# The second norm of a hybrid encoder block summed and rooted in column form, with a new order of mixer roots, squares and outputs and of weight steps in the channel mixer

## The chip, the cores and the metric

The program runs on the 8 cores of one Trainium2 chip (two dies: cores 0 to 3 and cores 4 to 7), each core for its own 256 of 2048 tokens, without any exchange between cores. The metric is the device time of one execution in microseconds (us), that of the slowest core; the figure quoted is the median over several executions. The engines are called here as in the profile: PE (TensorE, with PEld for its weight loads), DVE (VectorE), ACT (ScalarE), POOL (GpSimd) and SP (SyncE, which issues nearly all DMAs).

## The reference, cut to what matters

One layer of a hybrid block: a mixer sub-layer (an S5 state-space part beside causal pooling) and a channel mixer (a gated MLP with a causal depthwise convolution on the gate branch), each behind an RMSNorm with a shift and a scale made from the conditioning vector `c`, and a last RMSNorm.

```python
def hybrid_layer(x, c, ...):
    mod = jax.nn.silu(c) @ w_ada + b_ada
    sh1, sc1, gt1, sh2, sc2, gt2 = jnp.split(mod, N_MOD, axis=-1)
    h = modulate(rms_norm(x, g_norm_mix), sh1, sc1)       # first norm
    z_in = h @ w_in                                       # u | p
    ...                                                   # S5, GLU, pooling
    x = x + gt1[:, None, :] * (mixed @ w_out)
    h = modulate(rms_norm(x, g_norm_ffn), sh2, sc2)       # second norm
    v, g = jnp.split(h @ w_up, 2, axis=-1)
    g = causal_dwconv(g, w_conv, b_conv)
    x = x + gt2[:, None, :] * ((jax.nn.silu(g) * v) @ w_down)
    return x                                              # final norm follows
```

Here D_MODEL is 1024, D_FF is 2816 (22 tiles of 128), and all data are float32.

## The kernel before, in words

Features lie on partitions and tokens on the free axis. A core computes its own 256 tokens, and two tokens ahead of them for the convolution, so 258 columns (`MT`). Because the state-space part runs over the whole past, the core first projects 2048 tokens in 16 tiles of 128 (`u_tile(n)` on PE, n = 0 to 15).

**Precision.** Every large matmul is three: an operand is split into a high part in fp32r (made by ACT: `x_high`, `unit_high`, `own_high`) and a low part (made by DVE: `x_low`, `unit_low`, `own_low`), and `three` issues high*high, high*low and low*high.

**The weight ring.** Weights come as 82 units of 128x1024 in the order of `unit_g`, `unit_v`, `unit_d`. Four buffers each hold the raw unit, its high and its low part; SP loads unit u as soon as `ring_lo` says that the low part of unit u - 4 is made. ACT and DVE may write a unit's parts once PE is done with the unit four before it (`used`).

**The first norm, tile by tile.** For tile n, ACT squares x in two halves (`squares`, L480), PE sums the squares with ones (`sum_rows`, L1404, which stands between the matmuls of tile n after its third k), ACT copies the row out (`rows_out`, L490), PE turns it into a column (`sum_column`, L1411). Four tiles make a window: DVE forms mean and reciprocal (`window_start`, L881 and L882), ACT takes the square root (`window_root`, L502), DVE refines it in four short steps (`window_end`, L887 to L891) and writes the window's tiles from PSUM into `u` (`u_out`, L965). PE's tile 6 waits for output 0 (`u_ev` 1), and `pool_in`, 96 matmuls on the core's own tokens behind tile 9, waits for output 5 (`u_ev` 6) and for both halves of the own tokens' low part (`hp_lo` 2, made by `own_low`, L982). Behind it DVE builds tables of powers (L1016 to L1024), which PE transposes (`flip_powers`, L1516) between the matmuls of tiles 10 to 15.

**The second norm.** The output projection has 8 steps m. DVE adds the residual (`x1`, L1286), ACT squares it (`sqb`, L719) and makes the high part of `h2` (L722), DVE the low part (L1278). `norm_sum(k)` (L1693) multiplies a 128x128 matrix of ones with the 258 columns of squares, so the sum stands on every partition, as a row of 258. `h2` is not normalized: the channel mixer's first products start at once, and the factor `norm` (128x258) is multiplied in afterwards, on the gate (L1311) and on the value (L1322). In between lie L881, L882, ACT's root behind its table load (L506), and L887 to L891, all on 128x258.

**The channel mixer.** For each of 22 tiles j PE computes gate and value (`up`, L1351 to L1353) and, one tile behind, the down projection (`down`, L1754); it starts `down(j)` when the low part of `unit_d(j)` and the hidden tile's low part (`hid_lo`, L1328) are there. DVE's order in tile j: gate times norm and convolution (L1311 to L1315), the unit of `before`, for j = 3 to 10 a `mod_tile`, the value (L1322), the hidden tile (L1326), its low part behind ACT's copy (L754), the units of `behind` and `last`.

The order of work on each engine is the order in which the program is written; nothing is scheduled.

Of the kernel before, what the change touches and what calls it, by code (L numbers as in the profile page):

```python
# [21 lines left out]
ALU = mybir.AluOpType  # L22
# [61 lines left out]
def unit_g(j):  # L84
    return U_FF + (0 if j == 0 else 3 * j - 1)


def unit_v(j):
    return unit_g(j) + 1


def unit_d(j):
    return U_FF + (3 * j + 4 if j < NF - 1 else 3 * NF - 1)


def ring_units(j):

    before = [unit_v(j + 1)] if 0 < j < NF - 1 else []
    behind = [unit_d(j)] if j < NF - 1 else []
    last = [unit_g(j + 2)] if j < NF - 2 else [unit_d(NF - 1)] if j == NF - 2 else []  # L100
    return before, behind, last


# [19 lines left out]
def build(nc, I):  # L123
# [5 lines left out]
    def at(name, kib, shape, dtype=F32):  # L129
        size = int(np.prod(shape[1:])) * (2 if dtype == BF16 else 4)  # L130
        assert kib * 1024 + size <= LIMIT, name
        return nc.alloc_sbuf_tensor_at(name, list(shape), dtype, offset=base + int(kib * 1024))
# [102 lines left out]
    al = [at(f"hid_l{i}", 109.75 + i, [P, OWN], F32R) for i in range(2)]  # L235
    ga = [at(f"gate_n{i}", 111.75 + 1.0625 * i, [P, MT]) for i in range(2)]
    va = [at(f"value_n{i}", 113.875 + 1.0625 * i, [P, OWN]) for i in range(2)]
    ties = [at(f"ties{i}", 116.0625 + i / 16, [P, 6]) for i in range(2)]
    conv_sum, halo_off = at("conv_sum", 116.25, [P, NF]), at("halo_off", 116.5, [P, HALO])
    tiny = at("tiny", 116, [P, 8])  # L240
# [227 lines left out]
    def _(act):  # L468
# [27 lines left out]
        def window_root(i):  # L496
            c = slice(*WINDOW[i])
            half_root(stat[:, 3, c], stat[:, 2, c], ROOT_OF[i])
# [5 lines left out]
        def load_table(f, i):  # L504

            A.activation(tiny[:, i:i + 1], ones[:, 0:1], f)  # L506
# [100 lines left out]
        for n in range(2, NTILE):  # L607
            if n not in (5, 9):
                x_high(n)
            if n == 5:  # L610
                window_root(0)
            if n == 7:
                half_root(orow[3][:], orow[2][:], OWN_ROOT)
            if n == 9:
                squares(n)
                window_root(1)
            if n == 13:
                window_root(2)
            if n == 15:
                window_root(3)  # L620
            if n != 9:
                squares(n)
            if n == 4:
                part_rows(0)
            if n == 5:
                bias_out()
            if n == 6:
                own_rows()
            if n == 10:
                for m in range(4):  # L630
                    pool_out(m)
            if n == 8:
                own_scaled(range(4))
                own_high(0)
            for r in ROUNDS.get(n - 1, ()):
                e_copy(r)
            rows_out(n)
            if n == 4:
                part_columns(0)
                x_high(5)  # L640
                bias_row()
                power_tables()
                weight_tables()
            if n == 5:
                own_squares()
            if n == 7:
                unit_high(0)
                unit_high(1)
            if n == 8:
                x_high(9)  # L650
                own_scaled(range(4, KD))
                own_high(1)
                unit_high(2)
                unit_high(3)
        last_sums()
# [71 lines left out]
                act.wait_ge(part_out, 4)  # L727
                A.copy(h2h[:, :, MT:], b2[:].unsqueeze(2).to_broadcast([P, KD, 2])).then_inc(h_hi, 1)
        load_table(ACT.Sqrt, 0)
        half_root(row[3][:, 0:MT], row[2][:, 0:MT], 7)  # L730
        load_table(ACT.Silu, 1)
        act.wait_ge(ld_c, 48)
        A.activation(csl2[:], csl2[:], ACT.Silu).then_inc(c_ready, 1)

        for j in range(NF):
            before, behind, last = ring_units(j)
            t, g, v = ties[j % 2], ps[j % 2], ps[2 + j % 2]
            act.wait_ge(up_g, j + 1)
            A.activation(t[:, 0:1], g[:, MT:MT + 1], ACT.Identity, scale=conv_sum[:, j:j + 1], bias=col("conv", 3 * NF + j))
            for i in range(HALO):  # L740
                last_tie = A.mul(t[:, 2 + i:3 + i], g[:, MT:MT + 1], halo_off[:, i:i + 1])
            last_tie.then_inc(tie_r, 1)
            for u in before:
                unit_high(u)
            act.wait_ge(conv_r, j + 1)
            if j >= 2:
                act.wait_ge(hid_f, j - 1)
            A.activation(sg[j % 2][:], cv[j % 2][:], ACT.Silu).then_inc(silu_r, 1)  # L748
            act.wait_ge(up_v, j + 1)
            A.copy(t[:, 1:2], v[:, OWN:OWN + 1]).then_inc(tie_r, 1)  # L750
            act.wait_ge(hid_f, j + 1)
            if j >= 2:
                act.wait_ge(down_mm, j - 1)
            A.copy(ah[j % 2][:], hf[j % 2][:]).then_inc(hid_hi, 1)  # L754
            for u in behind + last:
                unit_high(u)
        load_table(ACT.Sqrt, 2)
        for k in range(KD):
            act.wait_ge(fin_r, k + 1)
# [91 lines left out]
    def _(dve):  # L851
# [273 lines left out]
        unit_low(1)  # L1125
        own_low(0)
        x_low(9)
        unit_low(2)
        own_low(1)
        unit_low(3)  # L1130
        window_start(4, 8)
        dve.wait_ge(tab_ready, 2)
        dve.wait_ge(ld_b, 32)
        in_step(0)
        in_step(1)
        window_end(4, 8, 3)
        u_out(4)
        u_out(5)
        u_out(6)
        u_out(7)  # L1140
        for i in range(2, 5):
# [152 lines left out]

        dve.wait_ge(n_mm, KD)
        norm = row[3][:, 0:MT]
        rstd_start(ps[4][:, 0:MT], row[1][:, 0:MT], row[2][:, 0:MT])
        unit_low(U_OUT + 4 + KD - 1)
        rstd_end(norm, row[1][:, 0:MT], row[0][:, 0:MT], 7)
        L(TT(norm[:, 0:HALO], norm[:, 0:HALO], col("tok_valid", PW - HALO, HALO), ALU.mult))  # L1300

        for j in range(NF):
            c, g, v = cv[j % 2][:], ps[j % 2], ps[2 + j % 2]
            a, t = ga[j % 2], ties[j % 2]
            before, behind, last = ring_units(j)

            dve.wait_ge(up_g, j + 1)
            if j >= 2:
                dve.wait_ge(silu_r, j - 1)
            dve.wait_ge(tie_r, 2 * j + 1)  # L1310
            L(TT(a[:], g[:, 0:MT], norm, ALU.mult))  # L1311
            L(TT(a[:, 0:HALO], a[:, 0:HALO], t[:, 2:2 + HALO], ALU.add))
            L(TS(c, a[:, 0:OWN], col("conv", j), t[:, 0:1], ALU.mult, ALU.add))
            L(STT(c, a[:, 1:1 + OWN], col("conv", NF + j), c, ALU.mult, ALU.add))
            STT(c, a[:, 2:2 + OWN], col("conv", 2 * NF + j), c, ALU.mult, ALU.add).then_inc(conv_r, 1)  # L1315
            for u in before:
                unit_low(u)
            if 3 <= j < 3 + KD:
                mod_tile(3 * KD + j - 3)
            dve.wait_ge(up_v, j + 1)  # L1320
            dve.wait_ge(tie_r, 2 * j + 2)
            L(TT(va[j % 2][:], v[:, 0:OWN], norm[:, HALO:], ALU.mult))  # L1322
            dve.wait_ge(silu_r, j + 1)
            if j >= 2:
                dve.wait_ge(hid_lo, j - 1)
            STT(hf[j % 2][:], va[j % 2][:], t[:, 1:2], sg[j % 2][:], ALU.add, ALU.mult).then_inc(hid_f, 1)  # L1326
            dve.wait_ge(hid_hi, j + 1)
            TT(al[j % 2][:], hf[j % 2][:], ah[j % 2][:].bitcast(F32), ALU.subtract).then_inc(hid_lo, 1)  # L1328
            for u in behind + last:
                unit_low(u)  # L1330
        mod_out(3)

        for k in range(KD):
# [14 lines left out]
    def _(pe):  # L1348
# [341 lines left out]

        def norm_sum(k):
            pe.wait_ge(x1_sq, k + 1)
            T.matmul(ps[4][:, 0:MT], ones[:], sqb[k % 2][:], start=k == 0, stop=k == KD - 1, skip_group_check=True).then_inc(n_mm, 1)  # L1693

        pe.wait_ge(mix_lo, KS)
        for m in range(AHEAD):
# [38 lines left out]
        def first_gate():  # L1735

            pe.wait_ge(*lo_of(unit_g(0)))
            pe.wait_ge(h_lo, KD)
            for k in range(KD - 1):
                up_part(0, 0, k)  # L1740
                if k == 2:
                    norm_sum(KD - 1)
            pe.wait_ge(h_lo, KD + 1)
            up_part(0, 0, KD - 1).then_inc(up_g, 1)

        def down(j):
            u = unit_d(j)
# [11 lines left out]
                last.then_inc(down_mm, 1)  # L1759

        first_gate()
        up(0, (1,))
        up(1)
        down(0)
        for j in range(2, NF):
# [8 lines left out]
                                start=k == 0 and i == 0, stop=k == KD - 1, skip_group_check=True)  # L1774
        last.then_inc(f_mm, 1)
        for i in range(OWN // P):
            pe.wait_ge(diag_r, i + 1)
            T.matmul(ps[0][:, i * P:(i + 1) * P], ones[:], f_diag[:, i], start=True, stop=True).then_inc(f_mm, 1)

    ctx.close()  # L1780
# [70 lines left out]
```

## Time and profile before

| | |
|---|---|
| median of 3 executions | 529.01 us (528.58 to 530.9) |
| the profiled execution | 532.14 us |
| span of its slowest core (core 3) | 530.6 us, so 1.5 us lie around it |
| spans of all cores | 521.6 to 530.6 us |
| busy, core 3: PE / DVE / ACT / POOL | 478.6 / 372.5 / 233.4 / 42.7 us |
| one unit's high part (ACT, L529) / low part (DVE, L1030) | 1.046 / 1.226 us, 82 of each |

How to read it: PE is busy for 90% of the span, but a busy PE is only one that has matmuls in its pipeline. What a change is worth has to be read from the stretch in which it stands. A row of a table of stretches gives the stretch in us from the start of the span, busy us and number of instructions of PE, PEld, DVE, ACT and POOL, then the granted clock of TensorE as a share of 2.4 GHz, the DMA share and GB/s. A row of waits gives who waited for whom, us in total, times, and the longest. A row of a timeline gives start, duration, engine, line, operation, and in brackets the idle time before it and what ended it.

### The profile page before, as it was taken

How to read it: one execution, taken by the hardware profiler on the slowest of the kernel's cores; microseconds unless marked ns; L12 is line 12 of the kernel's file. 1: busy time of each engine (PE TensorE's matmuls, PEld its weight loads, DVE VectorE, ACT ScalarE, POOL GpSimd, SP SyncE). 2: the span in 40 equal slices, each digit the busy share in tenths (PEclk: the TensorE clock that was granted, in tenths of full speed). 3: DMA queues.
4: the chain of work that ended last, by engine and by line, in shares of the span. 5: the costliest groups of instructions: out<-in, count | busy, mean ns of one | idle time of the engine just before them, and what ended most of it. 6: DMA issues, size and time to landing. Idle time of an engine off the chain costs nothing.

```text
span 530.6 us, 10581 instructions; the slowest of 8 cores (521.6 to 530.6 us)
## 1 busy us (share of the span) xinstructions
PE 478.6 (90%) x3510; PEld 414.6 (78%) x3510; DVE 372.5 (70%) x782; ACT 233.4 (44%) x453; POOL 42.7 (8%) x80
## 2 busy tenths in 40 slices
PE   3599979869997897898979997999999999999993
PEld 0266647659866795487767997999999999999993
DVE  4887347798599798356164577778878777777763
ACT  1362284811553505136244555445344454545353
POOL 2000000000000195435000000000000000000000
PEclk9989999979899999798879999888888989898985
DMA  7997432310420556369996233675765556454402
GB/s 216 335 309 259 133 104 60 116 42 22 115 63 2 133 148 201 103 165 325 337 338 230 98 112 119 223 254 166 271 200 202 181 174 202 166 183 146 142 1 81
DMA packets 28870, 88.52 MB, mean 167 GB/s; under 512 B 6864, under 2 KB 8016, under 8 KB 28304
## 3 DMA queue, kind: packets, MB, share of 16 engines
q1 hardware_dynamic: 26160, 86.72, 51.0%
q10 hardware_dynamic: 2656, 1.12, 0.8%
q8 instruction: 29, 0.48, 0.4%
q14 instruction: 25, 0.20, 0.2%
HBM read 83.50 MB, written 1.05 MB: 159 GB/s over the span
## 4 chain that ended last, share of the span: by engine, by line
PE 71%; DVE 11%; issue 6%; DMA 5%; ACT 4%; SPq 1%; DVEq 1%; ACTq 0%
PE bank L1754 13%; PE bank L1351 11%; PE bank L1353 10%; PE bank L1352 10%; PE bank L1457 4%; PE bank L1458 4%; DMA w_raw<-units 3%; PE bank L1464 3%; PE bank L1553 3%; PE bank L1404 1%; PE bank L1361 1%; PE bank L1582 1%; PE bank L1586 1%; ACT w_h L529 1%; PE bank L1516 1%
## 5 line engine op out<-in xcount | busy, mean ns | idle before, releaser
L1030 DVE TENSOR_TENSOR w_l<-w_raw,w_h 128x1024 fp32r<-128x1024 f32 x82 | 98.9, 1226 | 33.1 <-ACT w_h L529 33.0
L1351 PE MATMUL bank<-h_h,w_h 128*128 128x260 f32 (+1 forms) x352 | 104.7, 297 | 0.3 <-DVE h_l L1278 0.3
L1353 PE MATMUL bank<-h_h,w_l 128*128 128x260 f32 (+1 forms) x352 | 104.5, 297 | 0.0
L1352 PE MATMUL bank<-h_l,w_h 128*128 128x260 f32 (+1 forms) x352 | 104.3, 296 | 0.0
L529 ACT CAST w_h<-w_raw 128x1024 fp32r<-128x1024 f32 x82 | 83.6, 1046 | 27.1 <-PE bank L1353 16.2
L1351 PEld LDWEIGHTS bank<-h_h,w_h 128*128 128x128 f32 x352 | 73.5, 209 | 0.7 <-issue 0.6
L1352 PEld LDWEIGHTS bank<-h_l,w_h 128*128 128x128 f32 x352 | 73.5, 209 | 0.0
L1353 PEld LDWEIGHTS bank<-h_h,w_l 128*128 128x128 f32 x352 | 73.5, 209 | 0.0
L1754 PE MATMUL bank<-hid_h,w_h 128*128 128x256 f32 x176 | 52.8, 300 | 2.9 <-DVE w_l L1030 2.9
L1457 PE MATMUL bank<-wu_h,x_h 128*128 128x512 f32 x120 | 52.6, 438 | 0.2
L1754 PE MATMUL bank<-hid_l,w_h 128*128 128x256 f32 x176 | 52.6, 299 | 0.0
L1754 PE MATMUL bank<-hid_h,w_l 128*128 128x256 f32 x176 | 52.5, 298 | 0.0
L1458 PE MATMUL bank<-wu_l,x_h 128*128 128x512 f32 x120 | 47.9, 399 | 0.0
L1754 PEld LDWEIGHTS bank<-hid_h,w_h 128*128 128x128 f32 x176 | 37.4, 212 | 3.2 <-issue 3.0
L1754 PEld LDWEIGHTS bank<-hid_h,w_l 128*128 128x128 f32 x176 | 37.4, 213 | 0.0
L1754 PEld LDWEIGHTS bank<-hid_l,w_h 128*128 128x128 f32 x176 | 37.4, 213 | 0.0
L748 ACT ACTIVATE silu<-conv 128x256 f32<-128x256 f32 x22 | 9.2, 418 | 51.3 <-DVE conv L1315 51.3
L1464 PE MATMUL bank<-wu_h,x_l 128*128 128x512 f32 x120 | 31.7, 400 | 0.0
L1457 PEld LDWEIGHTS bank<-wu_h,x_h 128*128 128x128 f32 x120 | 23.1, 192 | 9.4 <-issue 6.2
L754 ACT CAST hid_h<-hid_f 128x256 fp32r<-128x256 f32 x22 | 8.9, 407 | 47.2 <-DVE hid_f L1326 47.2
L1464 PEld LDWEIGHTS bank<-wu_h,x_l 128*128 128x128 f32 x120 | 22.3, 191 | 5.2 <-issue 0.8
L939 DVE TENSOR_TENSOR x_l<-x_raw,x_h 128x1024 fp32r<-128x1024 f32 x16 | 19.6, 1222 | 9.0 <-ACT x_h L473 8.3
(324 smaller groups left out, 935.3 us busy)
## 6 DMA issues: line engine op xcount, KB each, us to landing
w_raw<-units SPq DMA_DIRECT2D x82, 512.0 KB, 4.3
mod_raw<-w_adr SPq DMA_DIRECT2D x24, 512.0 KB, 11.3
ada<-w_adr SPq DMA_DIRECT2D x16, 512.0 KB, 11.3
x_raw<-xu SPq DMA_DIRECT2D x16, 512.0 KB, 4.5
mod_raw<-w_ada SPq DMA_DIRECT2D x8, 512.0 KB, 4.8
x_own<-xo SPq DMA_DIRECT2D x2, 1120.0 KB, 12.5
wu_raw<-wu SPq DMA_DIRECT2D x4, 512.0 KB, 17.1
it_swapped<-it SPq DMA_DIRECT2D x4, 512.0 KB, 7.2
```

The costliest lines, as they stand in the source:

```text
L529: A.copy(wh[u % NH][:], raw[u % NR][:]).then_inc(ring_hi, 1)
L748: A.activation(sg[j % 2][:], cv[j % 2][:], ACT.Silu).then_inc(silu_r, 1)
L939: TT(xl[n % 2][:], xraw[n % 2][:], xh[n % 2][:].bitcast(F32), ALU.subtract).then_inc(x_lo, 1)
L1030: TT(wl[u % NH][:], raw[u % NR][:], wh[u % NH][:].bitcast(F32), ALU.subtract).then_inc(ring_lo, 1)
L1351: T.matmul(out, sh, mh, start=first, stop=False)
L1352: T.matmul(out, sh, ml, start=False, stop=False)
L1353: return T.matmul(out, sl, mh, start=False, stop=last)
L1457: T.matmul(o, xh[n % 2][:, k], wuh[:, k], start=k == 0, stop=False)
L1458: T.matmul(o, xh[n % 2][:, k], wul[:, k], start=False, stop=False)
L1464: last = T.matmul(o, xl[n % 2][:, k], wuh[:, k], start=False, stop=k == KD - 1)
L1553: last = T.matmul(ps[r % 4][:, g % 4 * P:(g % 4 + 1) * P], ee[:, h, g, :], us[:, h, g, :], start=h == 0, stop=h == 1)
L1754: last = T.matmul(o, s[u % NH][:, ks], m[j % 2][:], start=j == 0 and k % 2 == 0 and n == 0, stop=j == NF - 1 and n == 2, skip_group_check= ...
```

## The change

The diff has four parts.

1. **First-norm orders** (ACT and DVE). The root of the first window is put behind the squares of tile 5. The squares of tile 9 follow the high part of tile 9's x, and the second window's root follows `own_high(1)`; both stood behind `unit_high(3)`. On DVE the second window and outputs 4 and 5 move from behind two steps of the input map (`in_step`) to the place ahead of `unit_low(2)`, `own_low(1)` and `unit_low(3)`.
2. **The second norm.** The sums become columns: for each k three matmuls with squares as the stationary operand and one column of ones as the moving one. Mean, reciprocal, root and refinement run on 128x3. Three diagonal matrices carry the result, and PE spreads them over all partitions with a matrix of ones, between the third and fourth k of the first value product. DVE then copies the 258 columns from PSUM.
3. **The order in the channel mixer.** `unit_d(j)` is split ahead of the hidden tile's high and low part instead of behind them, the last `unit_d` one tile later, `mod_tile` at the end of a tile instead of ahead of the value.
4. **The silu of `c`** (128x1024, L733) moves from ahead of the channel mixer's loop to the end of its second tile.

```diff
 def ring_units(j):
-    before = [unit_v(j + 1)] if 0 < j < NF - 1 else []
+    before = [unit_v(j + 1)] if 0 < j < NF - 1 else [unit_d(NF - 1)] if j == NF - 1 else []
...
-    last = [unit_g(j + 2)] if j < NF - 2 else [unit_d(NF - 1)] if j == NF - 2 else []
+    last = [unit_g(j + 2)] if j < NF - 2 else []
...
         for n in range(2, NTILE):
             if n not in (5, 9):
                 x_high(n)
-            if n == 5:
-                window_root(0)
             if n == 7:
                 half_root(orow[3][:], orow[2][:], OWN_ROOT)
-            if n == 9:
-                squares(n)
-                window_root(1)
...
             if n != 9:
                 squares(n)
+            if n == 5:
+                window_root(0)
...
             if n == 8:
                 x_high(9)
+                squares(9)
                 own_scaled(range(4, KD))
                 own_high(1)
+                window_root(1)
                 unit_high(2)
                 unit_high(3)
...
-        half_root(row[3][:, 0:MT], row[2][:, 0:MT], 7)
+        half_root(nrow[3][:], nrow[2][:], 7)
         load_table(ACT.Silu, 1)
-        act.wait_ge(ld_c, 48)
-        A.activation(csl2[:], csl2[:], ACT.Silu).then_inc(c_ready, 1)
...
+            for u in behind:
+                unit_high(u)
             act.wait_ge(hid_f, j + 1)
...
         x_low(9)
+        window_start(4, 8)
+        window_end(4, 8, 3)
+        u_out(4)
+        u_out(5)
         unit_low(2)
         own_low(1)
         unit_low(3)
-        window_start(4, 8)
...
+        dve.wait_ge(ring_lo, 4)
         in_step(0)
         in_step(1)
-        window_end(4, 8, 3)
-        u_out(4)
-        u_out(5)
         u_out(6)
...
-        rstd_start(ps[4][:, 0:MT], row[1][:, 0:MT], row[2][:, 0:MT])
+        rstd_steps(nrow[3][:], ps[4][:, 0:3], nrow[1][:], nrow[0][:], nrow[2][:], 7, whole=False)
+        for i, c in enumerate((slice(0, P), slice(0, P), slice(P - HALO, P))):
+            TS(n_diag[i][:], ident[:, c], nrow[3][:, i:i + 1], nrow[0][:, i:i + 1], ALU.mult, ALU.mult).then_inc(diag_r, 1)
         unit_low(U_OUT + 4 + KD - 1)
-        rstd_end(norm, row[1][:, 0:MT], row[0][:, 0:MT], 7)
+        dve.wait_ge(n_mm, KD + 3)
+        L(V.tensor_copy(norm, ps[5][:, 0:MT]))
...
-            T.matmul(ps[4][:, 0:MT], ones[:], sqb[k % 2][:], start=k == 0, stop=k == KD - 1, skip_group_check=True).then_inc(n_mm, 1)
+            for i, t in enumerate((0, P, MT - P)):
+                last = T.matmul(ps[4][:, i:i + 1], sqb[k % 2][:, t:t + P], ones[:, 0:1],
+                                start=k == 0 and i == 0, stop=k == KD - 1, skip_group_check=True)
+            last.then_inc(n_mm, 1)
+
+        def norm_spread():
+
+            for i in range(3):
+                pe.wait_ge(diag_r, i + 1)
+                T.matmul(ps[5][:, i * P:min(i * P + P, MT)], ones[:], n_diag[i][:], start=True, stop=True).then_inc(n_mm, 1)
...
-                if k == 2:
+                if k == 0:
                     norm_sum(KD - 1)
...
+                last = up_part(0, 1, k)
+                if k == 2:
+                    norm_spread()
```

ACT around tiles 8 and 9, before (`own_f` and `hp_h` are the core's own tokens, `sq_x` the squares, `stat` the window's root, `w_h` a unit's high part):

```order
L490 COPY sum_row_65<-bank 128x136
L473 CAST x_h_89<-x_raw_87 128x1024
L582 ACTIVATE own_f<-own_f,b_51,a_50 128x280 x4
L586 CAST hp_h<-own_f 128x1120
L529 CAST w_h_182<-w_raw_178 128x1024
L529 CAST w_h_183<-w_raw_179 128x1024
L480 ACTIVATE sq_x_67<-x_raw_87 128x512
L480 ACTIVATE sq_x_68<-x_raw_87 128x512
L502 ACTIVATE stat<-stat 128x4
```

The same place with the change:

```order
L492 COPY sum_row_65<-bank 128x136
L475 CAST x_h_89<-x_raw_87 128x1024
L482 ACTIVATE sq_x_67<-x_raw_87 128x512
L482 ACTIVATE sq_x_68<-x_raw_87 128x512
L584 ACTIVATE own_f<-own_f,b_51,a_50 128x280 x4
L588 CAST hp_h<-own_f 128x1120
L504 ACTIVATE stat<-stat 128x4
L531 CAST w_h_182<-w_raw_178 128x1024
L531 CAST w_h_183<-w_raw_179 128x1024
```

The squares moved ahead of `own_f`, and the root moved ahead of both units.

DVE at the same time, before (`hp_l` is the own tokens' low part, `it` the input map):

```order
L939 TENSOR_TENSOR x_l_91<-x_raw_87,x_h_89 128x1024
L1030 TENSOR_TENSOR w_l_186<-w_raw_178,w_h_182 128x1024
L982 TENSOR_TENSOR hp_l<-own_f,hp_h 128x1120
L1030 TENSOR_TENSOR w_l_187<-w_raw_179,w_h_183 128x1024
L881 TENSOR_SCALAR stat<-sum_row_65 128x4
L882 RECIPROCAL stat<-stat 128x4
L1038 TENSOR_TENSOR it<-b_in_134,x_74 128x32x16
```

The same place with the change:

```order
L943 TENSOR_TENSOR x_l_91<-x_raw_87,x_h_89 128x1024
L885 TENSOR_SCALAR stat<-sum_row_65 128x4
L886 RECIPROCAL stat<-stat 128x4
L891 TENSOR_TENSOR stat<-stat 128x4
L892 TENSOR_TENSOR stat<-stat 128x4
L893 TENSOR_SCALAR stat<-stat 128x4
L895 TENSOR_TENSOR stat<-stat 128x4
L969 SCALAR_TENSOR_TENSOR u<-bank,stat,u_bias 128x32x16 x2
L1034 TENSOR_TENSOR w_l_186<-w_raw_178,w_h_182 128x1024
L986 TENSOR_TENSOR hp_l<-own_f,hp_h 128x1120
L1034 TENSOR_TENSOR w_l_187<-w_raw_179,w_h_183 128x1024
L1042 TENSOR_TENSOR it<-b_in_134,x_74 128x32x16
```

The whole second window and two outputs now stand ahead of the two units and of `hp_l`.

PE from the end of the output projection to the first gate product, before (`sq` are the squares of `x1`):

```order
L1353 MATMUL bank<-mix_h,w_l_187 128x258
L1693 MATMUL bank<-sq_207,ones 128x258
L1693 MATMUL bank<-sq_206,ones 128x258
L1351 MATMUL bank<-h_h,w_h_180 128x260
L1352 MATMUL bank<-h_l,w_h_180 128x260
L1353 MATMUL bank<-h_h,w_l_184 128x260
```

The same place with the change:

```order
L1363 MATMUL bank<-mix_h,w_l_187 128x258
L1704 MATMUL bank<-ones,sq_207 128x1 x3
L1704 MATMUL bank<-ones,sq_206 128x1 x3
L1361 MATMUL bank<-h_h,w_h_180 128x260
L1362 MATMUL bank<-h_l,w_h_180 128x260
L1363 MATMUL bank<-h_h,w_l_184 128x260
L1704 MATMUL bank<-ones,sq_207 128x1 x3
```

Each sum is three matmuls of one column where it was one of 258 columns, and the eighth follows the first k of the gate product instead of the third.

## Rows read from the trace of the kernel before

**Rows 1.** Stretches of core 3 from the output projection on:

```profile
274.40:308.20 33.80, 33.57 (x249) 28.93 (x249) 17.60 (x29) 15.83 (x29) 0.00 (x0) 0.95 0.54 189
308.20:323.20 15.00, 12.15 (x98) 11.91 (x98) 10.15 (x19) 9.07 (x21) 0.00 (x0) 1.00 0.17 58
333.00:415.00 82.00, 82.00 (x617) 82.00 (x616) 65.58 (x111) 34.66 (x75) 0.00 (x0) 0.81 0.65 224
423.40:517.20 93.80, 93.80 (x727) 93.68 (x725) 68.33 (x117) 45.94 (x96) 0.00 (x0) 0.86 0.44 147
```

**Rows 2.** Stretches of core 3 and of core 5 (last two rows):

```profile
129.70:144.70 15.00, 15.00 (x93) 11.86 (x92) 8.10 (x14) 6.97 (x14) 0.00 (x0) 0.81 0.44 108
...
334.00:420.00 86.00, 79.95 (x649) 78.45 (x648) 68.84 (x116) 38.37 (x82) 0.00 (x0) 0.99 0.61 211
129.70:144.70 15.00, 15.00 (x105) 12.00 (x105) 11.16 (x19) 7.44 (x15) 0.00 (x0) 1.00 0.52 110
```

**Rows 3.** Waits in the loop, core 4 and core 5 (last row):

```profile
PE bank L1754 <- DVE w_l L1030: 9.0, 9, 2.9
...
PE bank L1754 <- DVE hid_l L1328: 3.0, 1, 3.0
```

**Rows 4.** Waits of core 3 between 69 and 116 us:

```profile
PE bank L1404 <- ACT sq_x L480: 5.3, 2, 3.0
PE bank L1351 <- DVE u L965: 4.2, 1, 4.2
```

**Rows 5.** Timeline of ACT, core 3, around tiles 8 and 9:

```profile
98.55 2.16 ACT L582 ACTIVATE own_f<-own_f,b,a 128x280 f32<-128x280 f32 x4
103.72 1.15 ACT L480 ACTIVATE sq_x<-x_raw 128x512 f32<-128x512 f32 x2
```

**Rows 6.** Timeline of DVE, core 3, at the same time:

```profile
102.97 1.23 DVE L1030 TENSOR_TENSOR w_l<-w_raw,w_h 128x1024 fp32r<-128x1024 f32 x1 [2.88 <-ACT w_h L529]
104.11 1.32 DVE L982 TENSOR_TENSOR hp_l<-own_f,hp_h 128x1120 fp32r<-128x1120 f32 x1
112.87 2.73 DVE L965 SCALAR_TENSOR_TENSOR u<-bank,stat,u_bias 128x512 f32<-128x512 f32 x4 [0.17 <-DVE stat L891]
115.52 0.68 DVE L1038 TENSOR_TENSOR it<-b_in,x 128x512 f32<-128x512 f32 x1
```

**Rows 7.** Waits of DVE, core 3, 130 to 145 us, then timeline:

```profile
DVE x_l L939 <- ACT x_h L473: 4.2, 2, 2.2
DVE t_buf L1016 <- PE bank L1516: 2.7, 3, 1.0
...
144.36 0.62 DVE L1016 TENSOR_TENSOR t_buf<-tbase,lc 128x448 f32<-128x448 f32 x1 [1.02 <-PE bank L1516]
```

**Rows 8.** Stretches of core 3 behind the pool input:

```profile
114.50:121.00 6.50, 6.46 (x29) 6.50 (x30) 6.50 (x12) 0.40 (x1) 0.00 (x0) 0.53 0.01 4
145.00:181.00 36.00, 32.32 (x218) 24.65 (x217) 34.33 (x68) 16.77 (x40) 0.00 (x0) 1.00 0.17 48
```

**Rows 9.** Timeline of PE, core 3: norm sum, first down, one-column sums:

```profile
303.64 0.60 PE L1693 MATMUL bank<-sq,ones 128*128 128x258 f32 x2
303.88 0.47 PE L1351 MATMUL bank<-mix_h,w_h 128*128 128x258 f32 x1
304.19 0.28 PE L1352 MATMUL bank<-mix_l,w_h 128*128 128x258 f32 x1
...
323.25 0.36 PE L1754 MATMUL bank<-hid_h,w_h 128*128 128x256 f32 x1 [2.86 <-DVE w_l L1030]
...
517.09 2.96 PE L1773 MATMUL bank<-ones,final_sq 128*128 128x1 f32 x26
```

**Rows 10.** Timeline of ACT, then of DVE in the final norm, core 3:

```profile
308.98 1.28 ACT L506 ACT_TABLE_LOAD   x1
310.28 0.20 ACT L506 ACTIVATE tiny<-ones 128x1 f32<-128x1 f32 x1
...
523.08 0.60 DVE L1341 TENSOR_SCALAR final_diag<-ident,final_row,final_row 128x128 f32<-128x128 f32 x2
```

More of the change, by code:

```diff
@@ L237, in build @@
     va = [at(f"value_n{i}", 113.875 + 1.0625 * i, [P, OWN]) for i in range(2)]
+    n_diag = [at("norm_diag0", 63.75, [P, P]), at("norm_diag1", 64.25, [P, P]), at("norm_diag2", 64.8125, [P, HALO])]
+    nrow = [at(f"norm_column{i}", 65.875 + i / 32, [P, 3]) for i in range(4)]
     ties = [at(f"ties{i}", 116.0625 + i / 16, [P, 6]) for i in range(2)]
@@ L754, in _ @@
             A.copy(ah[j % 2][:], hf[j % 2][:]).then_inc(hid_hi, 1)
-            for u in behind + last:
+            for u in last:
                 unit_high(u)
+            if j == 1:
+                act.wait_ge(ld_c, 48)
+                A.activation(csl2[:], csl2[:], ACT.Silu).then_inc(c_ready, 1)
         load_table(ACT.Sqrt, 2)
@@ L1317, in _ @@
                 unit_low(u)
-            if 3 <= j < 3 + KD:
-                mod_tile(3 * KD + j - 3)
             dve.wait_ge(up_v, j + 1)
@@ L1326, in _ @@
             STT(hf[j % 2][:], va[j % 2][:], t[:, 1:2], sg[j % 2][:], ALU.add, ALU.mult).then_inc(hid_f, 1)
+            for u in behind:
+                unit_low(u)
             dve.wait_ge(hid_hi, j + 1)
             TT(al[j % 2][:], hf[j % 2][:], ah[j % 2][:].bitcast(F32), ALU.subtract).then_inc(hid_lo, 1)
-            for u in behind + last:
+            for u in last:
                 unit_low(u)
+            if 3 <= j < 3 + KD:
+                mod_tile(3 * KD + j - 3)
         mod_out(3)
@@ L1744, in first_gate @@
             up_part(0, 0, KD - 1).then_inc(up_g, 1)
+            pe.wait_ge(*lo_of(unit_v(0)))
+            for k in range(KD):
+                last = up_part(0, 1, k)
+                if k == 2:
+                    norm_spread()
+            last.then_inc(up_v, 1)
         def down(j):
@@ L1761, in _ @@
         first_gate()
-        up(0, (1,))
         up(1)
@@ L1776, in _ @@
         for i in range(OWN // P):
-            pe.wait_ge(diag_r, i + 1)
+            pe.wait_ge(diag_r, i + 4)
             T.matmul(ps[0][:, i * P:(i + 1) * P], ones[:], f_diag[:, i], start=True, stop=True).then_inc(f_mm, 1)
```

## The prediction

> **What bounds the kernel now.** I read the stretches first, then the waits inside them, then the timelines of the places that the diff touches. From the output projection on PE sets the pace: it is busy for 33.57 of 33.80 us, and in the loop for all of 82.00 and 93.80 us [rows 1]. In between, while the second norm is made, it is busy for 12.15 of 15.00 us; the missing 2.86 us are one wait, of the first down product for the low part of its unit [rows 9]. In the loop the cores differ. Core 3, the slowest, has a granted clock of 0.81 to 0.86 and no wait; core 5 has 0.99 and a busy PE for only 79.95 of 86.00 us [rows 1, 2]. The missing time there is PE waiting for DVE's low part of a unit: 9.0 us in nine waits on core 4, the first of them the 2.86 us just named; core 5 adds 3.0 us for the last hidden tile [rows 3]. So the slowest core loses in the loop through its clock, the others through waits, and only the others can gain there.
>
> Earlier, between 69 and 116 us, PE waits for ACT's squares (5.3 us, in tiles 5 and 9) and for output 5 (4.2 us) before the pool input [rows 4]. Behind it DVE waits 4.2 us for ACT's x and 2.7 us for PE's transposes, until 144.36 us [rows 7]; both are late because the pool input was late. From 145 to 181 us DVE is busy for 34.33 of 36.00 us [rows 8], so what DVE has gained by then is kept.
>
> **Part 1, the first-norm orders (core 3).** The root of the first window falls behind two squares, which take 1.15 us as a pair [rows 5]. DVE's refinement, its outputs 0 to 3 and, through output 0, PE's tile 6 come later by that: I take 1.0 (0 if PE's own work hid it, 1.2 at most). PE's wait for the squares of tile 5 shrinks, but tile 6 gives that back. Everything up to tile 9 is then 1.0 later.
>
> At tile 9 the order pays. The squares go from 103.72 us to where `own_f` starts, 98.55 us [rows 5]; PE's second wait for squares goes. DVE ended `x_low(9)` at 102.97 - 2.88 = 100.09 us and waited 2.88 us for ACT's unit [rows 6]. Now it starts the second window there and waits for the root, which ACT reaches behind squares (1.15) and `own_f` (2.16) and the high part that follow x: a wait as long as the old one. Up to the third input step DVE has the same work as before in another order. So that step, at 115.52 us before, starts 1.0 later, near 116.5. Counting back from it: two outputs (2 x 0.66 from 2.73 for four), eight steps of 0.60 (0.68 each, overlapping), and a low part of 1.23 lie behind `own_low(1)`, and it ends near 116.5 - 1.3 - 4.8 - 1.2 = 109.2 us; output 5 is older. PE took its first pool matmul at 112.87 + 2 x 0.66, plus a wake-up, 114.5 us; now at 109.3. That is 5.2 us earlier, and the pause before it is under 1 us instead of 4.2. Behind the old pause the clock stood near its lower level, 0.53, and 29 matmuls took 6.50 us [rows 8], half the pace of the upper level; without it PE is some 3 us further still when the pool input ends.
>
> Then DVE is late, not PE. From 115.52 to 144.36 us it had 28.84 - 4.2 - 2.7 = 21.9 us of work. Starting at 116.5 it can be at the same table step at 138.4 us, 6.0 earlier. Against that, PE now reaches the first transposes and waits there for DVE's first table, for about 5 us by the same counting. If a slow stretch like that of rows 8 follows this pause, PE's next transposes lose half of 6.5 us, and the gain falls to 2.7. Nothing excludes either; I take the middle, 4.4. ACT's and SP's queues take the same order: the loads of the input map wait for `own_f`, now 1.0 + 1.15 later, but the input steps that need them stand behind `own_low(1)` and another unit now, and start later as well.
>
> **Part 2, the second norm.** A sum of 258 columns holds PE for 0.55 us from its first matmul to the second ordinary one behind it, less 0.12 for the ordinary one: 0.43 us [rows 9]. The column form issues six passes (three matmuls, two passes each, as the row form shows x2 for one). Its like is the final norm: 26 passes in 2.96 us, 0.11 each [rows 9], so 0.67, and 0.24 more for each sum. The projection has PE busy throughout, so five sums add 1.2 us before the last output; two more stand at its very end, where PE has its 0.23 us of idle time [rows 1] in a wait for squares, and I take them as hidden there. The eighth adds 0.24, and the spread, again six passes, 0.67 (1.3 if a 128-column pass cost what a 258-column pass does). PE does 1.2 + 0.24 + 0.67 = 2.1 us more ahead of the first down product.
>
> What does the wait do? The sums end near 310.5 us. ACT's table load starts 1.2 later than at 308.98 and is through 1.30 us after its start [rows 10], so the root runs at 311.5. Three short refinements and three diagonals (two take 0.60 [rows 10]) end near 313.5, and PE reaches the spread at 308.2 + 1.2 + 24 x 0.12 + 0.67 + 9 x 0.12 = 314.0 (0.12 for a matmul, by core 5's 649 in 79.95 us [rows 2]): no wait. The Trainium skill's page "ScalarE: Activation LUTs", section "What ACT_TABLE_LOAD costs", counts a drain of about 1.38 us to each load, 2.66 in all. By that the root would come 1.4 later, PE would wait 0.9 at the spread, and part 2 would gain nothing; the trace has ACT's next instruction 1.30 us behind the start of the load [rows 10], so the sum goes without it. DVE copies the norm at 315.0 and starts the gate near its old time. Then the unit is split during ACT's copy instead of behind it, and the hidden tile is ready near 321.5 us. PE comes only at 323.25 - 2.86 + 2.1 = 322.5. So the wait of 2.86 us goes, and PE's added 2.1 us take its place: a gain of 0.8. Its bounds are 2.8, if the passes hide behind their neighbours, and a loss of 1, if a pass costs twice as much.
>
> **Parts 3 and 4, the loop.** Core 3's PE has no wait there to lose, so the earlier unit and the later `mod_tile` give nothing; ACT's silu of `c` (1 us) falls into an engine busy for half the time. The last unit now stands between convolution and value of tile 21: 1.2 us on the chain to the last down product, of which DVE's wait for ACT's silu hides a part. On core 3 that chain and PE arrive together, so I take 0.4 lost (0 to 1.2). On core 5 the same tile waited for two units and PE for 3.0 us [rows 3]; there it gains.
>
> **The sum.** 4.4 + 0.8 - 0.4 = 4.8 us on core 3: span 530.6 to 525.8, the profiled execution 532.14 to 527.3. The median of before is 529.01, 3.1 below its profiled execution; less 4.8 it is 524.2.
>
> **The rivals.**
> - *Another core decides.* On core 5 DVE was busy for 11.16 of the 15.00 us in which core 3's was for 8.10 [rows 2]: 3.1 us less idle time to win. Part 1 is then worth 6.0 - 3.1 = 2.9, or nothing after a slow stretch; 1.5, with 0.8 - 0.4, gives 527.1. For it: a median 3 us below the profiled execution. Against it: cores of that kind gain in the loop too.
> - *The loop's waits decide.* If the slowest core in most executions is one with waits, it loses the other 6.1 of core 4's 9.0 us and some 2 of the last 3.0: 1.5 + 0.8 + 6.1 + 2 = 10.4, 518.6 us. Against it: the lower clock of core 3.
> - *The clock takes it all, slower than before.* A PE with fewer pauses may be granted 0.81 where it had 1.00. At 0.81 617 matmuls take 82.00 us, 0.133 each [rows 1], at 0.99 649 take 79.95, 0.123 [rows 2]. So a us of work at the upper level costs between 0.08 more, by these, and 0.23, by the clock itself; I take 0.11, near the rows. The projection (33.8 us at 0.95) and a quarter of the last stretch (25 us; 0.86 lies so far between 0.81 and 1.00) still run mostly at the upper level on core 3 [rows 1]; all at 0.81 is 59 x 0.11 = 6.5 us, more than the gain of 4.8: 527.3 + 6.5 = 534. It decides from 4.8 / 0.11 = 44 us more at 0.81. The page "TensorE: Matmul & The Clock Gate", section "Seeing it yourself", of the Trainium skill has such a limit, 13/16, for a whole die when three of its cores run dense matmuls. By that rule cores 4 to 7 would fall to it with their waits gone; the trace agrees for core 3, and not for core 5, at 0.99 with PE busy for 93% [rows 2].
> - *The second norm does nothing or costs:* 1 us lost instead of 0.8 won, 526.0; inside the range.
>
> **How the numbers follow.** The likeliest, core 3's sum, has 0.45 and its own range 521.5 to 526.3. Another core 0.24, the waits 0.19, the clock 0.07, others 0.05. Leaving out the far ends of the waits and the clock, the range is 518.5 to 528.5. A measurement of this kernel can tell about 0.5%, 2.6 us, from no change. Faster (below 526.4) is the likeliest, the waits and a part of the first rival: 0.70. Same is the rest of that rival and a clock that takes half: 0.22. Slower 0.08.
>
> **What would show it.** The first pool matmul should come some 5 us earlier, without a slow stretch behind it, and DVE should have no idle time of 6.9 us before its tables; I am wrong there if PE waits long at the first transposes and DVE then waits as long as before. `norm_sum` should show 48 passes of 0.11 us, the first gate product should start 1.2 us later relative to the projection's start, and PE should not wait before the first down product. In the loop of cores 4 to 7 the waits for a unit's low part should be gone, and their clock tells whether it took the place.

## The result and the profile after

The changed kernel takes 515.14 us (median of 4, 513.97 to 515.39) where the kernel before takes 529.45 beside it: a ratio of 0.9723, 95% interval 0.9695 to 0.9750. It is faster by 14.3 us, and the prediction said 4.8. 515.14 lies below the whole predicted range of 518.5 to 528.5.

One thing has to be known to read this: the execution of before whose profile the prediction used had a lowered clock on cores 0 to 3 (0.90 to 0.92 on the mean), while medians and ratios below are over executions without one, in `base` all with 0.944 to 0.966 on every core. So I compare with a profile of that kind, called `base` here.

First the changed kernel's slowest core, core 2. The stretches answer to [rows 1]: projection, second norm, and two of the loop.

```profile
272.10:307.90 35.80, 35.80 (x277) 31.90 (x277) 17.36 (x29) 15.61 (x28) 0.00 (x0) 0.93 0.53 191
307.90:322.90 15.00, 15.00 (x127) 14.95 (x127) 10.54 (x26) 8.74 (x20) 0.00 (x0) 1.00 0.20 67
333.00:415.00 82.00, 82.00 (x689) 82.00 (x688) 72.49 (x122) 42.58 (x88) 0.00 (x0) 1.00 0.71 238
415.00:499.80 84.80, 83.88 (x702) 83.70 (x701) 63.60 (x110) 41.98 (x88) 0.00 (x0) 1.00 0.45 149
```

In the second norm PE is busy for 15.00 of 15.00 us, where it was for 12.15. In the 82 us of the loop it does 689 matmuls where core 3 did 617, with the same 82.00 us busy: the clock is 1.00 instead of 0.81. The last stretch lacks 0.92 us, which is the loop's only wait (all of PE's waits of core 2 from 300 to 502 us):

```profile
PE bank L1779 <- DVE hid_l L1336: 0.9, 1, 0.9
```

The same waits of `base`, core 0, which answer to [rows 3]:

```profile
PE bank L1754 <- DVE w_l L1030: 8.6, 8, 2.9
PE bank L1754 <- DVE hid_l L1328: 3.0, 1, 3.0
```

`base`'s cores all have waits of this size, and no stretch near 0.81: all eight stand at 1.00 from 330 to 490 us, as do those of the changed kernel. From its own trace each kernel's stages come out as follows (medians over the eight cores, us):

| from - to | base | after |
|---|---|---|
| first matmul on x - first pool matmul | 90.9 | 84.3 |
| first matmul on x - last matmul on x | 155.4 | 153.2 |
| first projection matmul - first gate matmul | 34.2 | 35.1 |
| first gate matmul - first down matmul | 15.0 | 13.0 |
| first - last down matmul | 191.6 | 178.9 |

So 12.7 us of the gain lie in the channel mixer's loop, to which the prediction gave a loss of 0.4.

### The profile page after: what moved, and what is told of

It is laid out like the page before. It is cut to its first block, busy times and chain, and to the rows that moved or that the text cites. A ratio compares the mean times of both kernels' runs of the same rounds, so it can differ in the third digit from the quotient of the medians.

```text
span 513.8 us, 10665 instructions; the slowest of 8 cores (504.1 to 513.8 us)
## 1 busy us (share of the span) xinstructions
PE 462.1 (90%) x3548; PEld 399.9 (78%) x3548; DVE 369.7 (72%) x785; ACT 234.6 (46%) x453; POOL 43.0 (8%) x80
## 4 chain that ended last, share of the span: by engine, by line
PE 68%; DVE 14%; issue 7%; DMA 5%; ACT 4%; SPq 1%; DVEq 1%; ACTq 0%
PE bank L1779 12%; PE bank L1361 10%; PE bank L1363 10%; PE bank L1362 10%; PE bank L1467 4%; DMA w_raw<-units 3%; PE bank L1468 3%; PE bank L1474 3%; PE bank L1563 3%; PE bank L1371 1%; PE bank L1592 1%; PE bank L1414 1%; PE bank L1596 1%; PE bank L1704 1%; PE bank L1526 1%
## 5 line engine op out<-in xcount | busy, mean ns | idle before, releaser
L1361 PE MATMUL bank<-h_h,w_h 128*128 128x260 f32 (+1 forms) x352 | 99.6, 283 | 0.0
L1363 PE MATMUL bank<-h_h,w_l 128*128 128x260 f32 (+1 forms) x352 | 99.5, 283 | 0.0
L1362 PE MATMUL bank<-h_l,w_h 128*128 128x260 f32 (+1 forms) x352 | 98.8, 281 | 0.0
L1361 PEld LDWEIGHTS bank<-h_h,w_h 128*128 128x128 f32 x352 | 66.3, 188 | 0.0
L1362 PEld LDWEIGHTS bank<-h_l,w_h 128*128 128x128 f32 x352 | 66.3, 188 | 0.0
L1363 PEld LDWEIGHTS bank<-h_h,w_l 128*128 128x128 f32 x352 | 66.1, 188 | 0.0
L1779 PEld LDWEIGHTS bank<-hid_h,w_h 128*128 128x128 f32 x176 | 33.8, 192 | 1.1 <-issue 1.1
L1779 PEld LDWEIGHTS bank<-hid_h,w_l 128*128 128x128 f32 x176 | 33.7, 192 | 0.0
L1779 PEld LDWEIGHTS bank<-hid_l,w_h 128*128 128x128 f32 x176 | 33.7, 191 | 0.0
L1468 PEld LDWEIGHTS bank<-wu_l,x_h 128*128 128x128 f32 x120 | 23.1, 192 | 3.5 <-issue 0.2
```

The source lines that it names most:

```text
L1361: T.matmul(out, sh, mh, start=first, stop=False)
L1362: T.matmul(out, sh, ml, start=False, stop=False)
L1363: return T.matmul(out, sl, mh, start=False, stop=last)
L1468: T.matmul(o, xh[n % 2][:, k], wul[:, k], start=False, stop=False)
L1779: last = T.matmul(o, s[u % NH][:, ks], m[j % 2][:], start=j == 0 and k % 2 == 0 and n == 0, stop=j == NF - 1 and n == 2, skip_group_check= ...
```

## The experiments

Two theories stood against each other at first. **P**: the old order of the loop calls the clock of 0.81. **D**: 0.81 belongs to the execution, and the order costs waits alone. Later, for PE's waits in the loop: **M**, they come from the place of `mod_tile`; **O**, from the place of `unit_d(j)` behind the hidden tile; and **X**, they come from an exchange between DVE and ACT which takes longer than PE's own work.

**1. The kernel before, again** (`base`, no edit).

> The kernel before, unchanged, for its clock core by core over several executions: 527 to 531 us. Theory P (the order of the loop calls the clock of 0.81): in most executions at least one die has a mean granted clock near 0.90 to 0.92, and its loop, first to last down product, takes 192 to 195 us. Theory D (0.81 belongs to the chip or the execution, not to the kernel): the dies stand near 0.95 here as in the changed kernel, and the 192 us of the loop are waits alone.

Measured: 529.6 us (9 executions), ratio 1.0006 (0.9987 to 1.0025). In the profiled one both dies stand near 0.95:

```profile
die 0 (median of its cores): 524.7 us, clock 0.952
die 1 (median of its cores): 525.1 us, clock 0.949
```

The loop takes 191.5 to 192.4 us on every core. In the first profile it took 192.0 on cores 0 and 1 (lowered clock), 193.7 and 195 on cores 3 and 2, and 191.3 to 192.3 on the other die. P is out: this order runs without 0.81 in nine executions of ten, and is no faster for it.

**2. The loop's order taken back alone** (`undo_loop`; the changed kernel with parts 3 and 4 undone, shown here for `unit_d` on DVE):

```diff
-            for u in behind:
-                unit_low(u)
             dve.wait_ge(hid_hi, j + 1)
             TT(al[j % 2][:], ...).then_inc(hid_lo, 1)
-            for u in last:
+            for u in behind + last:
                 unit_low(u)
```

> Only the loop's order is taken back (parts 3 and 4); first-norm orders and the second norm in columns stay. Theory P: waits for the low part of unit_d come back on cores at the upper level, 0.81 on at least one die in most executions, the loop takes 190 to 193 us instead of 179 on every core, 527 to 529 us in all. Theory D: no 0.81, 6 us of waits and 3 us for the last hidden tile come back, 523 to 525 us. My recorded prediction for this part, 0.4 us, would give 515.

Measured: 526.5 us, ratio 0.9960 (0.9944 to 0.9975). No core is at 0.81, and PE has nine waits for a unit's low part again, 7.3 us, and 2.8 for the last hidden tile (core 4). D foretold 523 to 525: right in kind, but the loss is some 2 us larger. Parts 1 and 2 by themselves are worth 0.4%, 2 us, here.

**3. The loop's order alone, on the kernel before** (`only_loop`).

> The kernel before with the loop's order alone (parts 3 and 4). Theory P: no 0.81 from 340 us on, the loop takes 179 to 180 us plus nothing, the wait of 2.9 us before the first down product stays; 515.1 + 2.2 for the first norm + 0.9 for the second = 518 us. Theory D: a die still shows 0.81 in some executions and these take 525 us or more.

Measured: 515.0 us, ratio 0.9728 (0.9696 to 0.9760): the whole gain. The wait before the first down product is 1.2 us, not 2.9, though the second norm is in row form: I had expected it to stay. `unit_d(0)`, too, had stood behind the hidden tile. As D foretold, the lowered clock came with the new order too: one of this run's four executions took 530.5 us, with cores 4 to 7 at 0.89 to 0.94.

**4. The second norm taken back** (`undo_second`).

> Only the second norm is taken back to the row form; its wait of 2.9 us before the first down product returns. If only the loop's own waits matter: 515.1 + 0.9 = 516 us, no 0.81. If one pause of PE is enough to call the clock of 0.81 (rival), a stretch at 0.81 starts some 10 us behind it, near 330 us, on most cores, and costs 2 us or more: 518 to 522 us.

Measured: 513.8 us, ratio 0.9714 (0.9677 to 0.9751). The wait before the first down product is 1.2 us, not the 2.9 that I expected, and there is no stretch at 0.81. Nor is there a loss: with the new loop order the column form is worth nothing that can be measured.

**5. `mod_tile` back ahead of the value** (`undo_mod`).

```diff
             for u in before:
                 unit_low(u)
+            if 3 <= j < 3 + KD:
+                mod_tile(3 * KD + j - 3)
             dve.wait_ge(up_v, j + 1)
```

> The changed kernel with mod_tile back ahead of the value of tiles 3 to 10. Theory M (mod_tile's place makes the eight short waits of before): eight waits of 0.85 us return, 515.1 + 6.8 = 522 us. Theory O (the unit's place makes them: the low part of unit_d stood behind a hidden tile that waits for ACT): no wait returns, 515 to 516 us.

Measured: 514.2 us, ratio 0.9723 (0.9700 to 0.9747), no wait returns. The place of `mod_tile` does nothing.

**6. `unit_d(j)` back behind the hidden tile** (`undo_behind`; the diff of run 2 and its like on ACT, and no other).

> The changed kernel with the low and the high part of unit_d(j) back behind the hidden tile; the last unit_d stays in tile 21 and mod_tile at the end of its tile. Theory M: no short waits, 515 to 516 us. Theory O: the eight short waits of 0.85 us return, or more of them, and unit_d(0) is late again by 0.7 us: 522 to 523 us.

Measured: 526.2 us, ratio 0.9949 (0.9927 to 0.9970). The waits are back (PE, core 2):

```profile
PE bank L1775 <- DVE w_l L1032: 7.1, 9, 0.9
...
PE bank L1775 <- DVE hid_l L1332: 2.0, 1, 2.0
```

O holds, and M is out. The time is 3 us above what I expected.

**7. The last `unit_d` back at the end of tile 20** (`undo_last`).

```diff
-    last = [unit_g(j + 2)] if j < NF - 2 else []
+    last = [unit_g(j + 2)] if j < NF - 2 else [unit_d(NF - 1)] if j == NF - 2 else []
```

> The changed kernel with the last unit_d back at the end of tile 20. If this place alone made the wait of 3.0 us before the last down product: 3.0 us there instead of 0.9 and a stretch at 0.5 behind it, 515.1 + 2.1 + 1.7 = 519 us. If unit_d(20)'s place made it: the wait stays near 0.9, or goes, 514 to 515.5 us.

Measured: 515.9 us, ratio 0.9750 (0.9729 to 0.9772), not to be told from the changed kernel. The wait before the last down product is 0.6 us, shorter than the 0.9 of the new place, and the loop takes 178.6 us instead of 178.9.

**8. One edit on the kernel before** (`only_behind`: `unit_d(j)` ahead of the hidden tile's parts, on ACT and DVE).

> The kernel before with one edit: unit_d(j) ahead of the hidden tile's high and low part on ACT and DVE. Theory O: the eight short waits go (6.8 us) and the first wait halves (1.7), the last one of 3.0 us stays or shrinks: 529.2 - 8.5 = 520.5 us, 516 if the last wait goes with its slow stretch. Theory M: only the first wait shrinks, 527 us.

Measured: 514.9 us, ratio 0.9734 (0.9707 to 0.9761). The eight changed lines of this edit give the change's whole gain, without part 1, 2 or 4. PE's waits are 1.4 us before the first down product and 0.6 before the last. The time is 5.6 us under the 520.5 that I put first; 516 stood for the case that the last wait goes, and it went.

**9. `mod_tile` made small in the kernel before** (`no_mod`), to test why the unit is late in eight tiles only.

```diff
-            STT(t, t, 1.0, csl2[:], ..., accum_out=modc[:, c:c + 1])
+            w = D if n < 3 * KD else 32
+            STT(t[:, 0:w], t[:, 0:w], 1.0, csl2[:, 0:w], ..., accum_out=modc[:, c:c + 1])
```

> The kernel before, with the eight mod_tile of the loop cut from 1024 columns to 32 (the last gate vector is then made from a part of its sum only). Theory X (before's loop is paced in tiles 3 to 10 by an exchange of DVE and ACT, 9.68 us round, of which mod_tile is 1.14): the round falls under PE's 8.61, the short waits go without any change of the order of units, 8 x 1.07 = 8.6 us: 529.2 - 8.6 = 520.6 us; the first wait (2.9) and the last (3.0) stay. Rival (the unit's low part is late there whatever DVE has beside it): 528 us or more.

Measured: 519.5 us, ratio 0.9827 (0.9806 to 0.9848). The short waits are gone with the order untouched, and the loop takes 182.3 us instead of 191.6; what stays are the first and the last (PE, core 4):

```profile
PE bank L1755 <- DVE w_l L1030: 2.9, 1, 2.9
PE bank L1755 <- DVE hid_l L1329: 2.3, 1, 2.3
```

**10. The first-norm orders taken back** (`undo_first`).

> The changed kernel without the first-norm orders. My recorded prediction for them, 4.4 us on core 3 and 1.5 on others, would give 516.6 to 519.5 us. By the runs so far (loop alone 515.3, loop and first norm 514.9) they are worth 0.5 us at most: 515 to 516 us.

Measured: 515.7 us, ratio 0.9747 (0.9726 to 0.9768), beside 0.9744 (0.9719 to 0.9769) for the changed kernel. The first-norm orders as a whole are worth nothing that these times can tell.

**11. What the runs point to** (`best`): on the kernel before, `unit_d(j)` moved, the silu of `c` moved, the first-norm orders but for the first root. This is the root's place in it:

```diff
+            if n == 5:
+                window_root(0)
             if n == 7:
                 half_root(orow[3][:], orow[2][:], OWN_ROOT)
...
                 squares(n)
-            if n == 5:
-                window_root(0)
```

> The kernel before with unit_d(j) ahead of the hidden tile, the later silu of c, and the first-norm orders but for the root of the first window, which stays ahead of the squares; the row form of the second norm, mod_tile and the last unit as before. If the root's place costs 1.0 us as I predicted, and the columns cost what PE's projection grows by: 513.5 to 514.3 us. If both are swallowed by later waits: 514.5 to 515.5, as the changed kernel.

Measured: 512.6 us, ratio 0.9695 (0.9675 to 0.9714). It is the fastest kernel of this study, with an interval just below that of the changed kernel in run 12; from run 4, which differs in the root, `mod_tile` and the last unit, it can't be told.

**12. The changed kernel again** (`after2`).

> The changed kernel again, to stand beside the other three on the same chip: 514 to 515.5 us by every theory.

Measured: 515.2 us, ratio 0.9744 (0.9719 to 0.9769).

## Why the prediction was wrong, step by step

**The loop (parts 3 and 4): the step that failed.** It is the sentence "Core 3's PE has no wait there to lose, so the earlier unit and the later `mod_tile` give nothing", and the use made of it: the gain of core 3, at its clock of 0.81, was taken off the median of 529.01 us. That median is of other executions, all faster than the profiled one. In those of `base` no core is held by its clock, all eight lose by waits, and there the new order takes 12.7 us off the loop. What it gives a core at 0.81 is not shown, as no profile of a new order has one.

Nor was the busy PE of core 3 a proof that PE set the pace. Here is one tile of `base`, core 0, from its DVE timeline, from one `unit_d` to the next:

```profile
388.30 2.36 DVE L1030 TENSOR_TENSOR w_l<-w_raw,w_h 128x1024 fp32r<-128x1024 f32 x2 [0.60 <-ACT w_h L529]
390.58 0.42 DVE L1311 TENSOR_TENSOR gate_n<-bank,row 128x258 f32<-128x258 f32 x1
...
394.02 1.22 DVE L1212 SCALAR_TENSOR_TENSOR mod_raw<-mod_raw,c_silu 128x1024 f32<-128x1024 f32 x1
...
395.82 0.49 DVE L1326 SCALAR_TENSOR_TENSOR hid_f<-value_n,ties,silu 128x256 f32<-128x256 f32 x1 [0.24 <-DVE value_n L1322]
396.96 0.43 DVE L1328 TENSOR_TENSOR hid_l<-hid_f,hid_h 128x256 fp32r<-128x256 f32 x1 [0.65 <-ACT hid_h L754]
397.99 2.36 DVE L1030 TENSOR_TENSOR w_l<-w_raw,w_h 128x1024 fp32r<-128x1024 f32 x2 [0.60 <-ACT w_h L529]
```

and ACT's side of the same moment:

```profile
396.45 0.41 ACT L754 CAST hid_h<-hid_f 128x256 fp32r<-128x256 f32 x1 [2.88 <-DVE hid_f L1326]
396.77 1.99 ACT L529 CAST w_h<-w_raw 128x1024 fp32r<-128x1024 f32 x2
```

The round is 397.99 - 388.30 = 9.69 us. DVE waits in it three times: 0.24 for itself, 0.65 for ACT's copy of the hidden tile, and 0.60 for the unit's high part, which ACT starts only behind that copy. None of the three is a wait for PE. PE needs 72 matmuls a tile, 8.61 us in the changed kernel, and waits for the rest. The same round stands in the profile that I predicted from (core 3, DVE):

```profile
356.27 0.48 DVE L1326 SCALAR_TENSOR_TENSOR hid_f<-value_n,ties,silu 128x256 f32<-128x256 f32 x1 [0.24 <-DVE value_n L1322]
357.40 0.42 DVE L1328 TENSOR_TENSOR hid_l<-hid_f,hid_h 128x256 fp32r<-128x256 f32 x1 [0.65 <-ACT hid_h L754]
...
365.94 0.48 DVE L1326 SCALAR_TENSOR_TENSOR hid_f<-value_n,ties,silu 128x256 f32<-128x256 f32 x1 [0.24 <-DVE value_n L1322]
```

From one hidden tile to the next are 9.67 us. And 72 of core 3's 0.133 us at 0.81 are 9.6 us: its PE was as slow as the round of DVE and ACT, so it showed no wait. I read "busy" as "sets the pace", and took the one price for the other.

The same tile in the changed kernel, core 2:

```profile
387.93 0.43 DVE L1319 TENSOR_TENSOR gate_n<-bank,row 128x258 f32<-128x258 f32 x1
...
392.03 0.48 DVE L1332 SCALAR_TENSOR_TENSOR hid_f<-value_n,ties,silu 128x256 f32<-128x256 f32 x1 [0.24 <-DVE value_n L1328]
392.44 1.22 DVE L1034 TENSOR_TENSOR w_l<-w_raw,w_h 128x1024 fp32r<-128x1024 f32 x1
393.57 0.42 DVE L1336 TENSOR_TENSOR hid_l<-hid_f,hid_h 128x256 fp32r<-128x256 f32 x1
394.20 1.23 DVE L1034 TENSOR_TENSOR w_l<-w_raw,w_h 128x1024 fp32r<-128x1024 f32 x1 [0.21 <-ACT w_h L531]
...
396.54 0.43 DVE L1319 TENSOR_TENSOR gate_n<-bank,row 128x258 f32<-128x258 f32 x1
```

`unit_d` now fills the time in which ACT copies the hidden tile: 0.65 is gone, 0.60 is 0.21, and the round is 396.54 - 387.93 = 8.61, PE's own time. With a small `mod_tile` (`no_mod`, core 2) the old order comes to 396.21 - 387.57 = 8.64 with its waits in place, which is theory X:

```profile
387.57 0.48 DVE L1327 SCALAR_TENSOR_TENSOR hid_f<-value_n,ties,silu 128x256 f32<-128x256 f32 x1 [0.24 <-DVE value_n L1323]
388.70 0.43 DVE L1329 TENSOR_TENSOR hid_l<-hid_f,hid_h 128x256 fp32r<-128x256 f32 x1 [0.65 <-ACT hid_h L754]
...
396.21 0.48 DVE L1327 SCALAR_TENSOR_TENSOR hid_f<-value_n,ties,silu 128x256 f32<-128x256 f32 x1 [0.24 <-DVE value_n L1323]
```

**The rival that came true was priced too low.** "The loop's waits decide" stood at 518.6 us with a chance of 0.19, with 6.1 + 2 = 8.1 us for the loop. The loop gained 12.7. The start times of the first down matmul of each tile on `base`, core 0, show where the rest lies. Tiles slowed by a short wait come up to 1.1 us late each, where the wait shows 0.85 (it is counted from the end of a matmul of 0.28 us, while the next could have started 0.12 behind the start of the last): 7.3 us and 0.3 in other tiles. The first tile takes 1.4 us too long, although its wait lies ahead of it, and the last one 3.6, of which the wait itself explains 3.0 - 0.9 = 2.1. In both, PE is slow behind a pause of 2.86 and of 3.00 us (stretches of core 0; PE alone):

```profile
323.70:327.10 3.40, 3.01 (x14) 0.50 0.56 190
327.10:330.50 3.40, 3.40 (x30) 0.99 0.32 123
511.50:514.90 3.40, 3.40 (x17) 0.50 0.00 0
```

14 matmuls stand where the next stretch has 30. 7.3 + 0.3 + 1.4 + 3.6 = 12.6.

The 1.4 is no cost of its own, though. On cores 3 and 6 of `base` the clock stays at 1.00 behind the same pause and the first tile takes 8.7 us, but one or two more tiles are slowed by a short wait. The first 20 tiles together take 181.2 to 181.5 us on all eight cores, with the slow stretch or without, and 172.1 in the changed kernel: the round of DVE and ACT decides. So I sized its waits at 6.1 us where they cost 9.1, and the last tile at 2 where it cost 3.6 or more. I had asked what a slow stretch costs for the pool input, and not for that last wait.

**Part 1, the first-norm orders: 4.4 predicted, 1 to 2 in the traces, none to be told in the time.** The head of the step held: the first pool matmul comes 84.3 us behind the first matmul on x, where it came 90.9 in `base` and 90.2 in run 10, so about 6 us earlier (5.2 predicted), the squares of tile 9 and output 5 no longer hold PE, and the slow stretch behind the pool input is gone. Two things ate it. DVE had less idle time to win than on core 3, whose 8.10 busy us of 15.00 [rows 2] were seen at the lowered clock. DVE's waits of `base`, core 0, from 105 to 150 us:

```profile
DVE x_l L939 <- ACT x_h L473: 4.1, 2, 2.1
DVE w_l L1030 <- ACT w_h L529: 2.9, 1, 2.9
DVE t_buf L1016 <- PE bank L1516: 0.9, 2, 0.6
```

and of the changed kernel, core 2:

```profile
DVE stat L891 <- ACT stat L504: 2.7, 1, 2.7
DVE x_l L943 <- ACT x_h L475: 1.7, 1, 1.7
DVE t_buf L1020 <- PE bank L1526: 1.4, 2, 0.9
```

7.9 us became 5.8. The wait for the root took the place of the one for the unit, as foretold. And PE, now early, waits for DVE's first table, and its clock falls with that pause, which I had as one end of the bound (PE's timeline, then a stretch, core 2):

```profile
132.63 1.09 PE L1526 MATMUL bank<-ident,t_buf 128*128 128x128 f32 x4 [4.32 <-DVE t_buf L1028]
...
130.30:137.10 6.80, 4.46 (x13) 3.62 (x14) 6.59 (x12) 0.84 (x2) 0.00 (x0) 0.50 0.12 26
```

The last matmul on x comes at 153.2 us, 2.2 earlier than in `base` and 0.9 earlier than in run 10: at the lower end of 2.7 that I had, or under it, and not the 4.4 that I took. Over all traces it comes at 152.2 to 153.7 us with these orders (eight traces) and at 153.6 to 155.4 without (five, the first profile aside). That the time of run 10 shows none of it decides little, as its interval and that of the changed kernel reach 1.1 and 1.3 us either way. The price of the moved root, 1.0 us, is not seen. In `best`, where the root stays ahead of the squares, PE waits 3.0 us for the squares of tile 5; in the changed kernel it waits 1.6 for them and then 1.0 to 2.6 for output 0. But a core starts tile 6 at 53.6 to 55.7 us behind the first matmul on x in the changed kernel and at 53.4 to 55.8 in `best`, and the pool input at 82.6 to 85.1 and 82.3 to 84.7.

**Part 2, the second norm: 0.8 predicted, and a cover missed.** The column sums are 48 passes 0.11 us apart, as foretold, and lengthen the projection by 0.9 to 1.2 us (33.9 or 34.2 to 35.1; 1.2 predicted), and the way to the first down product shortens by 15.0 - 13.0 = 2.0 us, the 2.86 less 0.24 and 0.67 of the prediction. PE does not wait for the spread either (busy 15.00 of 15.00 us), and ACT's next instruction begins 1.30 us behind the start of the table load, as before. The drain of the Trainium skill's page "ScalarE: Activation LUTs", section "What ACT_TABLE_LOAD costs", which would have made 0.9 us of waiting there, is not seen. So the sum came out near the 0.8, but it was not the columns' own: the earlier unit, which I counted in it, belongs to part 3, and part 3 alone takes 1.7 of these 2.0 us, as runs 3 and 4 have 13.3 us in row form. (The columns alone take 1.2, by the 13.8 us of run 2.) In the company of part 3 the columns gain 0.3 and cost about 1. I had costed each part against the kernel before alone.

**The last unit** cost 0.3 us, 178.9 against 178.6 in run 7; 0.4 was predicted.

**The clock rival** (0.07, 534 us) did not come: a denser PE was not granted less in these profiles, as the row of core 2 with 82.00 of 82.00 us busy stands at 1.00. The rule of the Trainium skill's page "TensorE: Matmul & The Clock Gate", section "Seeing it yourself", would have put both dies at 13/16 here; all eight cores stand at 1.00 from 330 to 490 us. The price of 0.11 that I put on a us of work was well taken: a tile took 9.60 us at 0.81 on core 3 of the first profile, and 8.61 at 1.00.

## What to carry to other kernels

An engine that is busy all the time may still be no bound: work out, for one tile, how long the other engines' round takes with the waits among themselves, and compare it with the busy engine's work at its full clock. Here a lowered clock hid a round of 9.69 us behind matmuls of 9.6 us, and the cores of the other die, with their waits, showed the kernel as it mostly runs. That the profiled execution, at 532.14 us, lay above all three of the median (528.58 to 530.9) was the hint. Where one engine waits for another's short answer, put an independent piece of work there that is due soon, on both engines, instead of behind the answer; and cost each part of a change again with the others in place.

## What the runs showed of the hardware

PE's clock fell to 0.50, its lower level, behind the pause of 3.0 us before the last down product on all eight cores of `base`, behind that of 2.86 us before the first on six of them (on cores 3 and 6 it stayed at 1.00), and with the pause of 4.3 us on all eight cores of the changed kernel. It stayed at 1.00 behind the waits of 0.85 us that come once in every 9.7 us, and behind the pauses of 1.2 and 1.4 us before the first down product in runs 3 and 8. Waiting and a lowered clock came out alike in this loop: 191.5 to 192.4 us with waits at 1.00 (`base`), and 192.0 with 0.81 for much of the time and hardly a wait (cores 0 and 1 of the first profile). And the eight lines of run 8 gave some 14 us (529.4 to 514.9), where the waits that PE showed in the loop fell by less than 10, from 11.6 us (core 0 of `base`) to 2.0 (core 5).
